# A mixture-of-experts trunk: the down weights are issued by ScalarE instead of SyncE

## The edit

SyncE's stream no longer has the down weights: it issues the gate/up weights of expert after expert, each chunk when the chunk's buffer was last used. ScalarE's loop over all blocks becomes a loop over the experts with a loop over the expert's blocks in it. Behind the last block of an expert, ScalarE has made its copy of the first half of the block's result; it then waits for the whole down product (`y_ps`) and issues both chunks of the next expert's down weights on its own queue. The wait that the first chunk had, for `dn_used[0]`, becomes the wait for `y_ps`. The load of the down biases keeps a wait of its own.

```diff
--- before.py
+++ after.py
@@ -249,30 +249,13 @@
                     sp.dma_start(gu_buf[:, b, GK * c:GK * (c + 1), :],
                                  gu_src[bass.ds(e, 1)].rearrange("o p k n -> p (o k) n")[:, GK * c:GK * (c + 1), :]).then_inc(gu_in[b][c], 16)
 
-            def stream_dn_chunk(e, c, used):
-                sp.wait_ge(dn_used[c], used)
-                sp.dma_start(dn_buf[:, c], dn_src[bass.ds(e, 1), c].rearrange("o p j n -> p (o j) n")).then_inc(dn_in[c], 16)
-
-            def stream_dn(e):
-                used = blocks_before(e)
-                for c in range(DC):
-                    stream_dn_chunk(e, c, used)
-
-
             stream_gu(2, 0)
-            after_0 = blocks_before(1)
-            stream_dn_chunk(1, 1, after_0)
-            stream_dn_chunk(2, 0, after_0)
-            stream_dn_chunk(2, 1, blocks_before(2))
-
+            stream_gu(3, 1)
+            sp.wait_ge(dn_used[0], blocks_before(2))
             sp.dma_start(b_dn, b_down[0]).then_inc(S["bdn_in"], 16)
-            stream_gu(3, 1)
             with sp.Fori(2, E // 2) as pair:
-                stream_dn(pair * 2 - 1)
                 stream_gu(pair * 2, 0)
-                stream_dn(pair * 2)
                 stream_gu(pair * 2 + 1, 1)
-            stream_dn(E - 1)
             sp.dma_start(late[:, 0, :], ln2_g[0:1, :].to_broadcast([P, D])).then_inc(S["ln2_in"], 16)
             sp.dma_start(late[:, 1, :], ln2_b[0:1, :].to_broadcast([P, D])).then_inc(S["ln2_in"], 16)
             for h in range(TH):
@@ -379,8 +362,8 @@
             nc.scalar.copy(gates_t, ps[0:E, TB, 0:SEQ]).then_inc(S["gates_t_ok"], 1)
 
             act.wait_ge(S["bounds_ok"], 1)
-            n_blocks = act.value_load(bounds[0:1, E:E + 1], min_val=1, max_val=MAXB)
-            with act.Fori(0, n_blocks) as g:
+
+            def block_of(g):
                 now = g + 1
                 act.wait_ge(S["glu_ok"], now)
                 nc.scalar.activation(sig[:], glu[:], ACT.Sigmoid, scale=SWIGLU_ALPHA).then_inc(S["sig_ok"], 1)
@@ -392,6 +375,31 @@
                 nc.scalar.copy(rows_t[:], half(HB, 0).rearrange("p (b s) -> p b s", b=2)).then_inc(S["rows_t_ok"], 1)
                 act.wait_ge(S["y0_ps"], now)
                 nc.scalar.copy(y_sb[:, 0:512], ps[:, Y0, :]).then_inc(S["y0_sb"], 1)
+
+            def expert_of_act(e):
+                first = act.value_load(bounds[0:1, bass.ds(e, 1)], min_val=1, max_val=MAXB - 1)
+                end = act.value_load(bounds[0:1, bass.ds(e + 1, 1)], min_val=1, max_val=MAXB)
+                with act.Fori(first, end) as g:
+                    block_of(g)
+
+            def fetch_dn(e, c):
+                act.dma_start(dn_buf[:, c], dn_src[bass.ds(e, 1), c].rearrange("o p j n -> p (o j) n")).then_inc(dn_in[c], 16)
+
+            end = act.value_load(bounds[0:1, 1:2], min_val=1, max_val=MAXB)
+            with act.Fori(0, end) as g:
+                block_of(g)
+            act.wait_ge(S["y_ps"], end)
+            fetch_dn(1, 1)
+            fetch_dn(2, 0)
+            expert_of_act(1)
+            act.wait_ge(S["y_ps"], act.value_load(bounds[0:1, 2:3], min_val=1, max_val=MAXB))
+            fetch_dn(2, 1)
+            with act.Fori(2, E - 1) as e:
+                expert_of_act(e)
+                act.wait_ge(S["y_ps"], act.value_load(bounds[0:1, bass.ds(e + 1, 1)], min_val=1, max_val=MAXB))
+                for c in range(DC):
+                    fetch_dn(e + 1, c)
+            expert_of_act(E - 1)
 
 
         @block.vector
```

## What the kernel has to compute

```python
    def expert_block(args):
        xb, e = args
        h = xb @ w_gu[e] + b_gu[e]
        h_glu = jnp.minimum(h[:, :D_EXPERT], SWIGLU_LIMIT)
        h_lin = jnp.clip(h[:, D_EXPERT:], -SWIGLU_LIMIT, SWIGLU_LIMIT)
        act = h_glu * jax.nn.sigmoid(SWIGLU_ALPHA * h_glu) * (h_lin + 1.0)
        return act @ w_dn[e] + b_dn[e]
...
    x = _layer_norm(DEEPNORM_ALPHA * x + mixed, ln1_g[l], ln1_b[l])
    ffn = _moe(x, w_router[l], b_router[l], w_gate_up[l], b_gate_up[l], w_down[l], b_down[l])
    x = _layer_norm(DEEPNORM_ALPHA * x + ffn, ln2_g[l], ln2_b[l])
```

## Where the time went without the edit

| | before |
|---|---|
| time, median of 3 runs | 1086.83 us (1084.99 to 1091.21) |
| profiled execution, span | 1088.8 us |
| TensorE matmul busy | 946.0 us (87%) |
| VectorE busy | 249.4 us (23%) |
| ScalarE busy | 112.2 us (10%) |
| transfers | 422.59 MB, mean 388 GB/s |
| queue that holds SyncE's transfers | 77848 packets, 421.96 MB, 95.8% of 16 engines' span |
| gate/up weights: issues, median issue to landing | 128 of 2048 KB, 24.1 us |
| down weights in `dn_buf`: issues, median issue to landing | 63 of 2048 KB, 16.3 us |
| share of the chain that ended last | TensorE 63%, transfers 26%, SyncE's queue 8% |

### Its profile

How to read it: one execution, slowest core, us unless ns; L and a number is a source line. 1 busy time by engine, 2 the same in 40 slices (tenths; PEclk the granted TensorE clock), 3 DMA queues, 4 the chain that set the end, 5 groups by cost and what they waited for, 6 DMA issues and landing times.

```text
span 1088.8 us, 16845 instructions
## 1 busy us (share of the span) xinstructions
PE 946.0 (87%) x6739; PEld 367.4 (34%) x6740; DVE 249.4 (23%) x661; ACT 112.2 (10%) x265; POOL 7.3 (1%) x26
## 2 busy tenths in 40 slices
PE   8999998999669999997699997666977897976986
PEld 7884432333113333331133332211322332321322
DVE  3552511222112222221022221111211221211214
ACT  1300210111001111110011110000100110100100
POOL 1000000000000000000000000000000000000000
PEclk9999999999979999998899998888998998987998
DMA  9978689999999999999999999999999999999995
GB/s 328 410 281 337 252 353 396 418 388 372 417 418 388 381 416 372 376 372 417 419 406 417 380 373 417 417 417 419 418 419 418 417 412 417 392 417 417 396 420 224
DMA packets 80135, 422.59 MB, mean 388 GB/s; under 512 B 5804, under 2 KB 8152, under 8 KB 47352
## 3 DMA queue, kind: packets, MB, share of 16 engines
q1 hardware_dynamic: 77848, 421.96, 95.8%
q10 hardware_dynamic: 2272, 0.41, 0.2%
HBM read 421.30 MB, written 1.05 MB: 388 GB/s over the span
## 4 chain that ended last, share of the span: by engine, by line
PE 63%; DMA 26%; SPq 8%; issue 1%; DVE 1%; ACT 0%; DVEq 0%
DMA gu_buf<-in_w_gate_up_dram 21%; PE ps L797 20%; PE ps L767 12%; PE ps L834 12%; SPq L249 7%; PE ps L667 6%; DMA dn_buf<-in_w_down_dram 5%; PE ps L807 3%; PE ps L757 3%; PE ps L695 3%; PE ps L763 2%; SPq L254 1%; DMA gu_buf<-in_w_in_dram 0%; PE ps L682 0%; SPq L243 0%
## 5 line engine op out<-in xcount | busy, mean ns | idle before, releaser
L797 PE MATMUL ps<-gu_buf,rows_t 128*32 128x512 f32 x2944 | 379.5, 659 | 127.4 <-DMA gu_buf<-in_w_gate_up_dram 125.4
L797 PEld LDWEIGHTS ps<-gu_buf,rows_t 128*32 128x32 f32 x2944 | 95.3, 116 | 394.6 <-issue 202.7
L767 PE MATMUL ps<-mix,back 128*128 128x512 f32 x376 | 181.5, 606 | 0.0
L834 PE MATMUL ps<-dn_buf,act_t 128*32 128x512 f32 x1456 | 166.3, 595 | 1.3 <-DMA dn_buf<-in_w_down_dram 1.3
L619 DVE TENSOR_SCALAR glu<-ps 128x256 f32<-128x256 f32 x46 | 19.5, 425 | 404.2 <-PE ps L807 404.2
L630 DVE COPY mix<-ps 128x512 f32<-128x512 f32 x46 | 31.8, 692 | 247.2 <-PE ps L834 247.2
L767 PEld LDWEIGHTS ps<-mix,back 128*128 128x128 f32 x376 | 64.0, 190 | 65.2 <-issue 64.4
L386 ACT ACTIVATE sig<-glu 128x256 f32<-128x256 f32 x46 | 19.1, 416 | 576.5 <-DVE glu L619 576.5
L834 PEld LDWEIGHTS ps<-dn_buf,act_t 128*32 128x32 f32 x1456 | 42.4, 109 | 91.8 <-issue 73.9
L667 PE MATMUL ps<-turned,gu_buf 128*128 128x256 f32 x320 | 69.6, 379 | 1.3 <-DMA gu_buf<-in_w_in_dram 1.3
L667 PEld LDWEIGHTS ps<-turned,gu_buf 128*128 128x128 f32 x320 | 60.6, 190 | 9.7 <-issue 1.5
(11 more groups left out here) (173 smaller groups left out, 346.4 us busy)
## 6 DMA issues: line engine op xcount, KB each, us to landing
gu_buf<-in_w_gate_up_dram SPq DMA_DIRECT2D x128, 2048.0 KB, 24.1
dn_buf<-in_w_down_dram SPq DMA_DIRECT2D x63, 2048.0 KB, 16.3
gu_buf<-in_w_in_dram SPq DMA_DIRECT2D x4, 2048.0 KB, 17.1
gu_buf<-in_w_out_dram SPq DMA_DIRECT2D x2, 2048.0 KB, 14.4
gu_buf<-in_w_in_dram SPq DMA_DIRECT2D x2, 1024.0 KB, 6.6
xs<-in_x_dram SPq DMA_DIRECT2D x2, 512.0 KB, 3.6
late<-in_ln_g_dram SPq DMA_DIRECT2D x2, 512.0 KB, 21.6
late<-in_ln_b_dram SPq DMA_DIRECT2D x2, 512.0 KB, 18.3
```

The lines of the kernel that those rows point to most:

```text
L767: return [T.matmul(ps[:, 2 * h + c, :], back[:, P * h:P * (h + 1)], y_sb[:, 512 * c:512 * c + 512], start=False, stop=False, skip_group_ch ...
L797: ins = T.matmul(ps[SLOTS * j:SLOTS * (j + 1), HB, :], rows_t[:, k % 2, SLOTS * (k // 2):SLOTS * (k // 2 + 1)], gu_buf[:, b, k, :].rearran ...
L834: ins = T.matmul(ps[SLOTS * j:SLOTS * (j + 1), Y0 + c, :], act_t[:, m, SLOTS * j:SLOTS * (j + 1)], weights[j][:, 512 * c:512 * c + 512], s ...
```

## On the chip

Slower: a run takes 10.0% more time than it did.

| | before | after |
|---|---|---|
| time, median | 1087.49 us (4 runs, 1084.99 to 1091.21) | 1197.29 us (4 runs, 1197.15 to 1197.83) |
| ratio | | 1.1003, 95% interval 1.0969 to 1.1037 |
| profiled execution: time, span | span 1088.8 us | 1197.83 us, span 1196.1 us |
| TensorE matmul busy | 946.0 us | 951.4 us |
| mean granted clock of TensorE | 0.947 | 0.890 |

A forecast was written before the change was run, and what follows sets the result against it. Transfers were taken to bound one-block experts (30.0 us) and TensorE two-block ones (33 us). Earlier gate/up loads win 25 us, stalls for down weights return some 13: 12 us off 1086.8, predicted 1075 us, range 1057 to 1100.

The forecast's parts named there:

- The bounds: Loop over experts: 12.58 MB of weights take 30.0 us at 419 GB/s; a block takes TensorE some 16.5 us.
- The stall: Second half of the down product: weights wanted 14.5 us after issue, landing after about 18; 3 to 4 us at many boundaries.
- The step that failed: Expert boundaries: stalls cost only where transfers are not the bound, some 13 us of the 25 us gain, leaving 12 us.
- the 25 us: Stretches of full TensorE: queue empty while SyncE waits for the down result; 5.1 + 13.7 + 6.7 us, to be won.
- The 13 us: Expert boundaries: total given back by stalls for down weights where transfers are not the bound, about half of the gain.
- The other outcome that was named: About 18 one-block experts: down weights land 30 us after issue, loop 32 us instead of 30; about 1115 us; slower 0.24.

## Review

### Why the prediction was wrong

The main cause of the 110 us: the down weights lost their place ahead of the gate/up weights. They have one set of buffers, so they can be fetched only after the expert before has ended, and TensorE wants their second half some 14.5 us later; the gate/up weights have two buffers and are needed only by the next expert. With all weights on one queue and the down weights first, TensorE waited 1.3 us for down weights; after the change it waits 229.4 us for them and no more for gate/up weights. Three runs show that it is the place. The kernel before with only the order turned, gate/up weights first on SyncE's one queue, took 1175.2 us: 90 us of the loss without any second queue. With both sets of weights released only when the expert before has ended, one queue with the down weights first took 1096.5 us, and two queues side by side 1490.6 us. And with two queues, but the gate/up weights held until the down weights have landed, a two-block expert behind a two-block one took 33.1 us, as before (32.9), against 38.4 us after the change; that kernel still took 1200.5 us, for a reason of its own, at least in part: the hold leaves a hole in the transfers, 3.6 and 3.4 us at the two landings looked at, which costs where they are the bound.

- The bounds were right: 30.0 us of transfers for an expert's 12.58 MB at 419 GB/s, 16.45 us of TensorE for a block, and 25 us by which the transfers fell short of 419 GB/s in the stretches in which TensorE is full.
- The stall was right where it was worked out. For down weights that share the rate a landing after 18 us was estimated, and 17.4 us was measured at two-block experts; a stall of 3 to 4 us was estimated, and the two-block expert that was looked at waited 0.33 + 3.15 us. Such an expert takes 5.3 us more (38.2 us instead of 32.9); 1.6 us of that is the second half of the down product behind the wait, 3.51 us, most of it at a granted clock of 0.50, against 1.93 us at 1.00.
- The step that failed is "It costs only where the transfers are not the bound, and it eats about half of the gain": stalls of 13 us in all against 25 us won. It took the transfers to run on while TensorE stalls. They do so only until both gate/up buffers are full; then nothing can be issued until TensorE comes to the gate/up product of the expert's last block, and that stands behind the down product that waits. So the stall came back as idle time of the transfers, about 7 us at the two-block expert that was looked at (508 to 515 us). In the long stretch of two-block experts the rate fell from 387 to 327 GB/s, and nothing of the 25 us was won: each two-block expert behind a two-block one lost 5.5 us, 38 us in all. The 13 us pay for only four stalls of 3 to 4 us, and there are 14 two-block experts.
- Nor was the cost confined to where the transfers are not the bound. The other 69 us of the loop's 107 lie in the runs of one-block experts, each with the two-block expert behind it. A one-block expert uses its gate/up buffer at once, and so sets free a second load of 8.39 MB that competes with its own down weights: behind a two-block expert they land after 33 us, and the expert takes 37.5 us from issue to issue where its bytes need 30. The prediction put this at nothing.
- The other outcome that was named, down weights that land with all of an expert's bytes after 30 us, has the right mechanism. Its size was wrong: 2 us for each of 18 one-block experts, which is 36 us and so 1123 us and not the 1115 us that were stated, and nothing for the others; measured were 69 us in the runs of one-block experts and 38 us at the others.
- Not the cause: the second queue's rate (418 GB/s with two, 419 with one). The Trainium skill ("DMA: Bandwidth & Descriptors", Issuing engines are not separate DMA queues) says that transfers of several issuing engines run on the same 16 engines and interleave; this trace agrees. Nor is it mainly the later release of the first down chunk: with only that changed, the kernel before took 1096.5 us, 10 us more.
- Open is how the 22 us between the turned order on one queue and the change divide between the sharing with the second gate/up load and that later release.

### What to carry to other kernels

In these runs a queue's order was a priority. The wait that seems to hold up later loads may be what keeps the urgent ones ahead; before taking it out, ask for each stream how many buffers it has and how soon its bytes are needed, and keep the stream with one buffer first. Loading a stream with slack earlier won nothing here, because its buffers were soon full: the idle time of the transfers only moved behind the landing of the urgent one.

### What the runs showed of the hardware

- Two queues shared the rate by rows, not half and half: 4 KB rows against 8 KB rows got 35% of the rate (145 of 420 GB/s), against 4 KB rows 51% (208 of 410 GB/s).
- A load that SyncE issued upon the landing of another, with nothing else under way, cost 3.6 us of transfer time at 418 GB/s at one landing and 3.4 us at the next.
- The granted clock fell behind TensorE's waits: it was at 1.00 (2.4 GHz) while TensorE waited at 506 to 508 us after the change, and at 0.50 (1.2 GHz) from 510 to 512 us, so that 16 matmuls of the down product took 3.51 us there, against 1.93 us at 1.00 (503.78 us). Over the whole kernel the difference to before is small, since there the gate/up product had the waits: 5.4 us more busy time.
